# Expert weights loaded by two DMA queues: every second unit issued by ScalarE

**Trace summary.** How to read it: one execution, slowest core, us unless ns; L and a number is a source line. 1 busy time by engine, 2 the same in 40 slices (tenths; PEclk the granted TensorE clock), 3 DMA queues, 4 the chain that set the end, 5 groups by cost and what they waited for, 6 DMA issues and landing times.

```text
span 1615.3 us, 19637 instructions
## 1 busy us (share of the span) xinstructions
PE 1409.3 (87%) x8150; PEld 1148.3 (71%) x8150; DVE 1149.5 (71%) x935; ACT 909.6 (56%) x770; POOL 59.1 (4%) x98
## 2 busy tenths in 40 slices
PE   4689555969999555999999999999999999999991
PEld 3378244349999444888888888888888888888881
DVE  7885920056454352889888888888888888889883
ACT  4555140144433132676777767767777678677761
POOL 0001401010000001000000000000000000000001
PEclk9755877979999776999999999999999999999996
DMA  8922988999555123999999999999999999999972
GB/s 343 178 57 90 231 227 312 398 368 412 185 190 199 51 97 130 388 366 374 405 365 371 405 367 373 397 377 374 388 387 371 392 377 380 385 372 384 378 271 93
DMA packets 96657, 493.13 MB, mean 305 GB/s; under 512 B 20096, under 2 KB 31616, under 8 KB 43056
## 3 DMA queue, kind: packets, MB, share of 16 engines
q1 hardware_dynamic: 75472, 453.44, 74.1%
q10 hardware_dynamic: 13904, 16.26, 3.8%
q0 software_dynamic: 7184, 22.08, 3.7%
HBM read 471.85 MB, written 19.90 MB: 304 GB/s over the span
## 4 chain that ended last, share of the span: by engine, by line
PE 82%; DVE 7%; DMA 5%; ACT 2%; issue 1%; ACTq 1%; POOL 0%; SPq 0%; DVEq 0%; POOLq 0%
PE bank L1116 13%; PE bank L1120 13%; PE bank L1117 13%; PE bank L1143 6%; PE bank L1144 6%; PE bank L1148 6%; PE bank L909 3%; PE bank L1024 3%; PE bank L1025 3%; PE bank L1029 3%; PE bank L855 2%; PE bank L1005 2%; DMA s_mem<-ada_w 2%; PE bank L1128 1%; PE bank L1051 1%
## 5 line engine op out<-in xcount | busy, mean ns | idle before, releaser
L1401 DVE TENSOR_TENSOR w_lo<-weight_ring,w_hi 128x2048 fp32r<-128x2048 f32 x369 | 824.2, 2286 | 76.8 <-ACT w_hi L668 76.1
L668 ACT ACTIVATE w_hi<-weight_ring 128x2048 fp32r<-128x2048 f32 x369 | 685.6, 1914 | 56.6 <-PE bank L1148 53.8
L1116 PE MATMUL bank<-w_hi,x_hi 128*128 128x512 f32 x896 | 355.4, 397 | 1.4 <-DVE x_lo L1521 1.4
L1117 PE MATMUL bank<-w_hi,x_lo 128*128 128x512 f32 x896 | 350.1, 391 | 0.0
L1120 PE MATMUL bank<-w_lo,x_hi 128*128 128x512 f32 x896 | 240.4, 390 | 1.2 <-DVE w_lo L1401 1.2
L1120 PEld LDWEIGHTS bank<-w_lo,x_hi 128*128 128x128 f32 x896 | 168.7, 188 | 37.0 <-DVE w_lo L1401 1.7
L1116 PEld LDWEIGHTS bank<-w_hi,x_hi 128*128 128x128 f32 x896 | 168.9, 188 | 35.8 <-DVE x_lo L1521 1.8
L1117 PEld LDWEIGHTS bank<-w_hi,x_lo 128*128 128x128 f32 x896 | 169.0, 189 | 33.6
L1143 PE MATMUL bank<-w_hi,h_hi 128*128 128x512 f32 x448 | 175.1, 391 | 1.4 <-DVE h_lo L1516 1.4
L1144 PE MATMUL bank<-w_hi,h_lo 128*128 128x512 f32 x448 | 174.4, 389 | 0.0
L482 ACT ACTIVATE s_mem<-bank 128x512 f32<-128x512 f32 (+5 forms) x119 | 65.4, 603 | 144.9 <-PE bank L865 56.6
(11 more groups left out here) (241 smaller groups left out, 1223.5 us busy)
## 6 DMA issues: line engine op xcount, KB each, us to landing
weight_ring<-e_gate SPq DMA_DIRECT2D x112, 1024.0 KB, 7.2
weight_ring<-e_up SPq DMA_DIRECT2D x112, 1024.0 KB, 8.0
weight_ring<-e_down SPq DMA_DIRECT2D x112, 1024.0 KB, 7.1
s_mem<-ada_w SPq DMA_DIRECT2D x48, 1024.0 KB, 9.4
weight_ring<-w_gate SPq DMA_DIRECT2D x11, 1024.0 KB, 5.0
weight_ring<-w_up SPq DMA_DIRECT2D x11, 1024.0 KB, 6.7
weight_ring<-w_down SPq DMA_DIRECT2D x11, 1024.0 KB, 5.1
expert_rows<-late_mem POOLq DMA_DIRECT2D x1, 8192.0 KB, 56.3
```

The source lines that it names most:

```text
L668: nc.scalar.activation(w_hi[:, u % NPIECE], ring[:, u % NSLOT], ACT.Copy).then_inc(S("high"), 1)
L1116: mm(dst, x_hi[:, 4 * half + k, 0:P], wh[:, k], start=half == 0 and k == 0, stop=False)
L1117: mm(dst, x_lo[:, 4 * half + k, 0:P], wh[:, k], start=False, stop=False)
L1401: tt(w_lo[:, u % NPIECE], ring[:, u % NSLOT], w_hi[:, u % NPIECE].bitcast(F32), SUB).then_inc(S("low"), 1)
```

**Old kernel.**

- median of 3 runs: 1617.78 us (1615.14 to 1620.29)
- the profiled execution: 1616.94 us, span 1615.3 us
- mean granted clock of TensorE: 0.916 of full speed
- PE busy: 1409.3 us (87%)
- DVE busy: 1149.5 us (71%)
- ACT busy: 909.6 us (56%)
- the DMA queue that SP issues on (q1): 453.44 MB, 74.1% of 16 engines' span
- the DMA queue that ACT issues on (q10): 16.26 MB, 3.8% of 16 engines' span

**Computes.**

```python
def swiglu(h, w_gate, w_up, w_down):
    return (jax.nn.silu(h @ w_gate) * (h @ w_up)) @ w_down

def moe_swiglu(h, router, w_gate, w_up, w_down):
    logits = h.astype(jnp.float32) @ router.astype(jnp.float32)
    top_vals, top_idx = lax.top_k(logits, TOP_K)
    weights = jax.nn.softmax(top_vals, axis=-1)
    combine = jnp.sum(jax.nn.one_hot(top_idx, N_EXPERTS, dtype=jnp.float32) * weights[..., None], axis=-2)
    combine = combine.astype(h.dtype)
    out = jnp.zeros_like(h)
    for e in range(N_EXPERTS):
        out = out + combine[..., e:e + 1] * swiglu(h, w_gate[e], w_up[e], w_down[e])
    return out
```

**Patch.** Of the expert units, those with the numbers 7, 9, 11 and so on up to 335 (165 units) are left out of SP's loop. ACT issues each of them on its own DMA queue: after the conversion of unit i comes the load of unit i+2, where that is one of these. The wait for DVE to be done with the slot's last unit is kept. The second pass is unchanged. `full` is the semaphore of a slot on which the conversion waits.

```diff
@@ -242,6 +242,8 @@
                 return min(3 * c + 4, FFN_UNITS - 1)
             return max(3 * c - 1, 0) if kind == "gate" else max(3 * c, 1)
 
+        ACT_LOADS = range(NSLOT + 1, len(MAIN), 2)
+
         def experts(j):
 
             return NE if j is None else 2
@@ -351,7 +353,9 @@
 
             def expert_loads(j, e):
 
-                for kind, g, half in MAIN if j is None else PAIR:
+                for i, (kind, g, half) in enumerate(MAIN if j is None else PAIR):
+                    if j is None and i in ACT_LOADS:
+                        continue
                     u, n, loads = unit(j, kind, g, half)
                     sp.wait_ge(S("low"), n - (NSLOT - 1))
                     src = units[kind][bass.ds(e(g // NF1), 1), g % NF1, half].rearrange("o p n -> p (o n)")
@@ -765,11 +769,25 @@
             rows(bd[:, 3], norm_final, "rows_d")
 
 
+            def load_ahead(i):
+
+                kind, g, half = MAIN[i]
+                u, n, loads = unit(None, kind, g, half)
+                act.wait_ge(S("low"), n - (NSLOT - 1))
+                src = {"gate": e_gate, "up": e_up, "down": e_down}[kind][g // NF1:g // NF1 + 1, g % NF1, half]
+                act.dma_start(ring[:, u % NSLOT], src.rearrange("o p n -> p (o n)")).then_inc(full[u % NSLOT], 16)
+
             def stream(j):
 
                 def highs(kind, g):
                     for half in range(2):
-                        if not (j is None and MAIN.index((kind, g, half)) < NPIECE):
+                        if j is None:
+                            i = MAIN.index((kind, g, half))
+                            if i >= NPIECE:
+                                high(*unit(j, kind, g, half))
+                            if i + 2 in ACT_LOADS:
+                                load_ahead(i + 2)
+                        else:
                             high(*unit(j, kind, g, half))
 
                 def used(kind, g):
```

**Estimate beforehand.** TensorE set the time before; the change makes ACT's odd loads a chain of landings, 7.0 us per two units against TensorE's 5.53 us. 165 odd loads times the difference, 243 us, on 1617.8 us gives about 1860 us, range 1680 to 1960 us.

**After the run.** The kernel now needs 10.5% more time.

The changed kernel takes 1789.41 us (median of 4, 1779.45 to 1796.3) against 1617.51 us: 1.1055 times as long, 95% interval 1.1027 to 1.1082. The profiled execution, the shortest of the four, has a span of 1777.8 us, 162.5 us more than before.

A forecast was written before the change was run, and what follows sets the result against it.

The forecast's parts named there:

- No gain to be had: Expert stage: TensorE busy 100.00 of every 100 us, DMA share 0.97 to 0.98, no TensorE wait to remove; faster 0.03.
- The chain: ACT's odd loads: land, convert, issue, land; two units pass no faster than one landing plus some 0.1 us.
- When the issue happens: ACT's odd loads: if issue waits for the conversion's end, 4.9 + 1.9 = 6.8 us, nearly the same as 7.0 us.
- The landing beside an even load: Odd landing in the expert stage: 4.9 to 5.8 us with little else, overlap about 2 us, 7.0 us for two units.
- TensorE's own pace: Expert stage: 458 matmuls per 100 us, 76 a chunk of six units, so two units take 5.53 us.
- The way to end not slower: Expert stage: queues interleave, odd loads land within 5.5 us, TensorE stays full, 1618 us; within 0.3% 0.12.

**Why the prediction was right, and where its size was off.**

The prediction was 1860 us (1680 to 1960), slower with a chance of 0.85; measured were 1789 us against 1618 us.

**Main cause.** ACT asks for an odd unit only after it has got past its wait for the odd unit before. The odd loads so form a chain, one landing per two units: 6.63 us on average over 164 steps, where TensorE needs 5.67 us for two units. That is 157 us of the 162.5 us between the profiled spans. With ACT's issue moved one instruction earlier, ahead of that wait, on the same queues, four units pass per landing, and the kernel took 1617.97 us, ratio 0.9997 (0.9979 to 1.0015) to the kernel before.

**No gain to be had: right.** The prediction saw no wait that the change could remove. Before, TensorE was busy for 100 of 100 us in the stage, and conversions waited 2.8 us in all for loads, so faster issue could win nothing (us in total, times, longest, of the waits from 800 to 1550 us):

```profile
ACT w_hi L668 <- DMA weight_ring<-e_up: 2.8, 3, 1.0
```

The Trainium skill, "DMA: Bandwidth & Descriptors", section "Issuing engines are not separate DMA queues", says that DMAs of all issuing engines run on the same 16 DMA engines, and that several issuers only save the time of issuing. The runs agree: with the two queues kept and ACT's issue moved one instruction earlier, the time was that of one queue (ratio 0.9997).

**The chain: right.** The prediction had the odd loads wait for one another, one landing per two units. In the trace 163 of 164 odd loads were asked for within 0.1 us after the odd one before had landed, and DMA has 64% of the span on the chain that ended last (5% before). With the late request kept but all loads on SP's queue and none issued by ACT there was a loss too: 1718 us with the odd load issued ahead of the even one, and 1899 us in the other order, where SP's wait for a free slot comes into the chain as well. With ACT issuing only every fourth unit, so that four units pass per landing, the loss fell to 0.45%.

**When the issue happens.** The prediction left open whether ACT issues a load at the start or at the end of the conversion ahead of it, and priced both alike. The trace shows the start: both at 1213.07 us, and both at 1220.62 us. What holds the issue is the wait for the landed unit, and not the conversion: in the kernel in which ACT issued every fourth unit, 78 of its 83 loads went out before the conversion ahead of them began, by 2.1 us in the median.

**The landing beside an even load: right in kind, too long.** The prediction had 4.9 us for a landing alone and, as an estimate, about 2 us more for the even load that shares the DMA engines. With the even loads cut to an eighth, the odd ones landed in 4.8 us and the time was 1620 us (one run), so it is the sharing that makes the chain bind. But the overlap cost 1.6 us and not 2: the median landing was 6.5 us. The whole step, 7.0 us in the prediction, measured 6.63 us.

**TensorE's own pace: slightly too fast.** The prediction got 5.53 us for two units from the matmuls counted in 100 us and 76 matmuls a chunk. That left out eight transposes per expert, a little over one per chunk, which make it about 5.61 us. The loads issued from 700 to 1500 us (282) give 5.67 us. Both errors go the same way: the gain per step was 0.96 us and not 1.47 us, and the steps gave 157 us between the profiled executions (172 us between the medians) and not 243 us. The range reached down to 1680 us, so the time lay within it. Counting DMA issues over a long stretch would have been the better measure of pace.

**The way to end not slower: did not come, but its condition was right.** It needed odd landings within 5.5 us. With the even loads cut to an eighth they took 4.8 us, and the loss was gone.

**What to carry to other kernels.**

How early a load is asked for matters more than which queue it goes by. Before a load is put into a computing engine's program, look at the waits ahead of it there. If one of them is for an earlier load of the same stream, the time of a landing becomes a floor for the units between them; issue ahead of that wait, so that more units pass per landing, or from an engine that doesn't have it. To find such a chain, look for successive landings with nothing between them in the chain of work, while every engine has idle time. A long landing by itself is no sign: here 9.9 us cost nothing and 6.5 us cost a tenth of the time.

**What the runs showed of the hardware.**

- Being issued ahead of its neighbour on the same queue did not keep a load short. With all loads on SP's queue and the late odd load issued ahead of the even one, odd loads took 6.16 us on average, where I had expected 4.9 to 5.3 us, and the kernel took 1718 us and not 1612 to 1650 us. An even load issued a step earlier was still on its way at all but the last of them, with at least 2.3 us to go. The Trainium skill, "DMA: Bandwidth & Descriptors", section "Two DMAs through the same engine are not ordered", says that within one queue of one DMA engine descriptors start in order but are pipelined. That loads of one queue are on their way together agrees with it; that this is what lengthened the landings is argued, not shown.
- ACT's issue of a load does not wait for the conversion ahead of it to be done. Where that conversion had waited for its unit to land, both started together (at 1213.07 us); in the kernel with every fourth unit on ACT, the load went out at 1206.80 us and the conversion ahead of it began at 1208.12 us. ACT's next conversion was not held up by the 0.33 us of the issue (it started at 1214.88 us, when the 1.91 us conversion was ending).
